# First tile normalised by its rounding, products in another order, turned tiles and table reads moved: one change to an encoder block

## The chip, the core and the metric

The kernel runs on one core of a Trainium2 chip. The metric is the device time of one execution in microseconds. Five engines work side by side, each through its own queue in order: TensorE (PE: products and transposes through the array), VectorE (DVE), ScalarE (ACT), GpSimd (POOL) and SyncE (SP, which here issues loads and stores). They meet at semaphores only. A transfer started by SP, ACT or POOL runs on the 16 DMA engines of the core.

## The reference

Two batches (512 and 1024 tokens, 1024 channels, float32) pass through one layer with shared weights:

```python
def _layer(x, norm_g, w_in, b_gate, dw_w, dw_b, ln_g, ln_b, w_pw_a, rpb, w_o_b, w_out):
    h = _rmsnorm(x, norm_g)
    proj = h @ w_in                                  # 1024 x 9216
    a_val, a_glu, z_a, q, k, v, z_b, g_logits = jnp.split(proj, ...)
    y_a = (_conv_module(a_val, a_glu, dw_w, dw_b, ln_g, ln_b) * jax.nn.silu(z_a)) @ w_pw_a
    attn = _neighbourhood_attention(q, k, v, rpb)    # 16 heads, windows of 8 x 16 on a grid
    y_b = (attn * jax.nn.silu(z_b)) @ w_o_b
    gates = jax.nn.sigmoid(g_logits + b_gate)
    merged = g_a * y_a + g_b * y_b
    return x + merged @ w_out                        # then a last _rmsnorm with final_g
```

`_rmsnorm` multiplies by the reciprocal root of the mean square and by a weight for each channel.

## The kernel before

All products are float32 made from three products of a rounded type: each operand is split into a high part (rounded) and a low part (the rest), and high x low, low x high and high x high are summed in PSUM. The high part of a weight piece s is written by ScalarE (`split_hi`, semaphore `w_hi`), its low part by VectorE (`split_lo`, `w_lo`). `xs` holds the transposed, normalised input: 8 rows of 128 channels (k), two parts, 1536 tokens, that is 12 tiles of 128 tokens (t).

**Phase 1** (the first 82 us) makes `xs` and, at the same time, the first half of v, one group of 24 products for each tile (`token_group`, end counted in `g_done`). For tile t, ScalarE squares it and sums (`square`, `sq_ok`); VectorE turns the sum into a mean (`mean_square_x`, `ms_ok`); GpSimd takes the power -1/2 (`rstd_ok`). Tiles 0 to 4 are then normalised on VectorE (`normalise`, `xn_ok`) and transposed on TensorE (`h_t`, eight transposes, which stand in the middle of the group before). Tiles 5 to 11 are "shuffled": VectorE normalises them in four pieces and transposes them in blocks of 32 (`turn`, `xr_ok`), SP writes them to memory (`x_d`, four stores, `x_out`) and reads them back (`x_back`). From either source ScalarE writes the high half-tiles (`h_hi`, `x_hi`) and VectorE the low ones (`h_lo`, `x_lo`). A group waits for the low halves of its tile. ScalarE evacuates each group (`take_v`) and stores it. Each engine's order is written out by hand: on ScalarE, in step t, the squares to come, `h_hi(t+1)`, `take_v(t)`; on VectorE, in step t, the mean of tile t+3, `h_lo(t)`, `normalise(t+1)` for the early tiles, `turn(t+3)`. For tile 0 the norm weight is first spread over the partitions by a product with a row of ones into PSUM (`ng_ps`), which `normalise(0)` reads.

SP's queue in phase 1: tiles and weight pieces, then tile loads and shuffles in turn, then the mask (1.5 MB), the parameters and the next weight pieces.

**Phase 2** (up to about 1319 us) is a loop over 8 head pairs (`unit`), with six to eight weight tiles of three groups each, the scores and values of the attention between them, and the taps of the convolution on VectorE. Each unit's attention result `tb` (128 x 1536) goes to memory (`tb_d`); probabilities go out and come back through `p_d` (`load_probs`, semaphores `p_in`).

**Phase 3** reads the seven results of the earlier pairs back (`load_tb`, `tbs_in`; the last is still in place) and refills `xs` from them, in three token chunks of 512 (`refill_hi` on ScalarE, `refill_lo` on VectorE, 8 rows each), while TensorE does the last groups of the last unit. Then follow 24 groups with `w_o_b`, 24 with `w_pw_a` and 24 with `w_out`. After each of the first 48, VectorE forms gate times product and frees the bank (`gate(e)`, line 1419 for the first 24); two banks `pg` alternate, so group g + 2 waits for the release of group g.

Of the kernel before, what the change touches and what calls it, by code (L numbers as in the profile page):

```python
# [24 lines left out]
F32 = mybir.dt.float32  # L25
# [72 lines left out]
EARLY = 11  # L98
SHUFFLED = 5
# [71 lines left out]
def build(nc, x_prompt, x_sample, norm_g, w_in, b_gate, dw_w, dw_b, ln_g, ln_b, w_pw_a, rpb,  # L171
          w_o_b, w_out, final_g, masks, y_prompt, y_sample):
    with ExitStack() as ctx:
# [42 lines left out]
        xn = work[:, 11520:11520 + 2 * D].rearrange("p (s d) -> p s d", s=2)  # L216
        msk32 = work[:, 11520:11520 + MASKLEN]
        grow = work[0:1, 15680:15680 + D]
        onerow = work[0:1, 16704:16704 + P]
# [17 lines left out]
        q_hi, k_hi = qk[:, 0, :], qk[:, 1, :]  # L237
        idle_ws = ws[:, 2:4].rearrange("p s h d -> p (s h d)")
# [68 lines left out]
        x_hi, x_lo = sem("x_hi"), sem("x_lo")  # L307
        w_ld = [sem(f"w_ld{i}") for i in range(2)]
        w_ld2 = [sem(f"w_ld2{i}") for i in range(2)]
        ng_in, gr_in, ng_ps = sem("ng_in"), sem("gr_in"), sem("ng_ps")  # L310
# [15 lines left out]
        tbs_in, c_in = sem("tbs_in"), [sem(f"c_in{k}") for k in range(KT)]  # L326
# [13 lines left out]


# [89 lines left out]
        def _(sp):  # L431
# [19 lines left out]
            sp.dma_start(ngb, norm_g[0:1, :].to_broadcast([P, D])).then_inc(ng_in, 16)  # L451
            for s in range(2, 4):
                piece_s(s, w_rows(w0, C_V * P, s))
            for t in range(2, 8):
                load_x(t)
            for s, c in ((S_A, C_A), (S_GLU, C_GLU)):
                piece_s(s, w_tile(w0, c * P))
            def shuffle_x(t):
# [3 lines left out]
                for a in range(4):  # L462
                    src = xn[32 * a:32 * a + 32, t % 2, :].rearrange("p (g n) -> p g n", g=4)
                    sp.dma_start(spot[a], src).then_inc(x_out, 16)  # L464
# [65 lines left out]
            def load_tb(k):  # L530
                sp.dma_start(home(k), tb_d[k]).then_inc(tbs_in, 16)
# [56 lines left out]
            load_tb(6)  # L588
            sp.wait_ge(pv_done, BLOCKS * PAIRS)
# [56 lines left out]
        def _(pool):  # L646
            nc.gpsimd.memset(ident[:], 0.0).then_inc(const_ok, 1)
            nc.gpsimd.memset(half, -0.5).then_inc(const_ok, 1)
            nc.gpsimd.memset(onerow, 1.0).then_inc(const_ok, 1)
            pool.wait_ge(const_ok, 3)  # L650
# [76 lines left out]
        def _(act):  # L727
# [128 lines left out]
            def refill_hi(phase, n, src_of, scale, ks=range(KT)):  # L856
# [3 lines left out]
                for k in ks:  # L860
# [8 lines left out]
            def refill_tb(n):  # L869
                if n == 0:  # L870
                    act.wait_ge(tbs_in, 16 * 7)
                    act.wait_ge(o_out, NCH * PAIRS)
# [231 lines left out]
        def _(dve):  # L1104
# [8 lines left out]
            def refill_lo(phase, n, src_of, scale, ks=range(KT)):  # L1113
                for k in ks:
                    dve.wait_ge(x_hi, 24 * phase + KT * n + k + 1)
# [10 lines left out]
            def normalise(t):  # L1126

                dve.wait_ge(rstd_ok, t + 1)
                if t == 0:
                    for hf in range(2):  # L1130
                        dve.wait_ge(ng_ps, hf + 1)
                        x = xt[:, 0, chunk(hf)]
                        nc.vector.scalar_tensor_tensor(x, x, rstd[:, 0:1], pS[hf][:], ALU.mult, ALU.mult).then_inc(xn_ok, 1)
# [6 lines left out]
            def turn(t):  # L1140
# [5 lines left out]
                dst = xn[:, t % 2, :].rearrange("p (g k i) -> p k g i", g=4, k=KT)  # L1146
# [5 lines left out]
                nc.vector.transpose(xn[:, t % 2, :], xn[:, t % 2, :]).then_inc(xr_ok, 1)  # L1152

            def h_lo(t, hf):
                dve.wait_ge(x_hi, 2 * t + hf + 1)
# [7 lines left out]
            split_s(0)  # L1163
            h_lo(0, 0)
# [580 lines left out]
```

## Time and profile before

| | us |
|---|---|
| median of 3 runs | 1743.12 |
| lowest, highest | 1741.56, 1745.41 |
| the profiled execution | 1739.94 |
| its span | 1738.1 |
| TensorE busy | 1726.1 (99%) |
| VectorE busy | 1162.3 (67%) |
| ScalarE busy | 466.8 (27%) |
| GpSimd busy | 200.2 (12%) |

The busy time of TensorE counts a product from its issue to its modelled end, so that it says that work was there, not at which rate it ran; the rate is read from the start times of a run of products. The timelines give start, length, engine, line, operation and, in brackets, how long the engine had been idle and what released it. A row with x24 merges 24 instructions.

### The profile page before, as it was taken

To read this page: it belongs to the slowest core of one execution; us is meant where nothing else is said; L and a number is where in the kernel's file an instruction comes from. 1 tells how busy PE (TensorE), PEld (TensorE's weight loads), DVE (VectorE), ACT (ScalarE), POOL (GpSimd) and SP (SyncE) were. 2 spreads that over 40 slices of the span, in tenths; PEclk is the share of its full clock that TensorE was granted. 3 is DMA by queue.
4 is the path that set the end of the run, shared out by engine and by line. 5 is a ranking of instruction groups with operands and counts; after the bars stand their busy time and mean duration, and the time that the engine had idled before them with its cause. 6 is when DMAs were issued, how large, how long until landed. Compare 5 with 4: busy or idle time off the path is not lost.

```text
span 1738.1 us, 24594 instructions
## 1 busy us (share of the span) xinstructions
PE 1726.1 (99%) x8604; PEld 1405.8 (81%) x8604; DVE 1162.3 (67%) x1797; ACT 466.8 (27%) x925; POOL 200.2 (12%) x251
## 2 busy tenths in 40 slices
PE   9999999999999999999999999999999999999998
PEld 7888877788888888888888888888877888888886
DVE  6549255897689489579669948976985755335332
ACT  5411133123122122222222222221334344102222
POOL 1110011011011011101101100210110064000001
PEclk9999999999999999999999999999999999999999
DMA  8751345545435625634543453463467765543223
GB/s 296 244 93 49 94 110 142 157 121 158 127 86 168 169 50 145 173 84 125 167 126 97 133 164 90 121 167 111 115 171 282 256 208 175 192 133 110 74 91 127
DMA packets 299177, 247.56 MB, mean 142 GB/s; under 512 B 117815, under 2 KB 252999, under 8 KB 298988
## 3 DMA queue, kind: packets, MB, share of 16 engines
q1 hardware_dynamic: 246666, 153.04, 32.2%
q10 hardware_dynamic: 48578, 79.97, 13.3%
q0 software_dynamic: 3872, 13.75, 3.2%
q8 instruction: 37, 0.61, 0.1%
q14 instruction: 24, 0.20, 0.0%
HBM read 158.78 MB, written 87.90 MB: 142 GB/s over the span
## 4 chain that ended last, share of the span: by engine, by line
PE 89%; DMA 5%; DVE 2%; SPq 1%; ACT 1%; issue 1%; ACTq 0%; POOL 0%; POOLq 0%; DVEq 0%
PE pg L1523 71%; PE pg L1541 12%; PE pO L1638 3%; PE pS L1621 3%; DMA raw<-in_w_in 1%; DMA x_d<-work 1%; DMA work<-p_d 1%; DMA work<-tb_d 1%; SPq L528 1%; ACT xs L867 0%; DMA p_d<-work 0%; SPq L464 0%; DMA c_d<-work 0%; DVE work L1298 0%; ACT work L764 0%
## 5 line engine op out<-in xcount | busy, mean ns | idle before, releaser
L1523 PE MATMUL pg<-xs,ws 128*128 128x512 f32 x5688 | 1312.0, 391 | 0.8 <-DVE work L1419 0.5
L1523 PEld LDWEIGHTS pg<-xs,ws 128*128 128x128 f32 x5688 | 1062.1, 188 | 232.9 <-issue 11.4
L1214 DVE SCALAR_TENSOR_TENSOR work<-work 128x1551 f32<-128x1551 f32 x240 | 438.5, 1827 | 4.6
L1541 PE MATMUL pg<-ws,xs 128*128 128x512 f32 x1008 | 237.0, 393 | 0.7 <-DVE xs L1157 0.7
L1541 PEld LDWEIGHTS pg<-ws,xs 128*128 128x128 f32 x1008 | 190.4, 189 | 41.6 <-DVE ws L1108 1.0
L680 POOL TENSOR_TENSOR work<-work 128x384 f32<-128x384 bf16 (+1 forms) x72 | 62.3, 866 | 981.1 <-DVE small L1286 968.3
L1286 DVE CUSTOM_DVE_ANT_0 work<-pS,work 128x384 f32<-128x384 f32 (+1 forms) x192 | 88.4, 510 | 114.7 <-PE pS L1621 113.9
L955 ACT ACTIVATE work<-work,small 128x384 f32<-128x384 f32 (+1 forms) x192 | 109.2, 570 | 156.0 <-DVE small L1286 156.0
L1108 DVE TENSOR_TENSOR ws<-raw,ws 128x1024 fp32r<-128x1024 f32 x89 | 110.2, 1239 | 38.5 <-ACT ws L733 38.5
L733 ACT ACTIVATE ws<-raw 128x1024 fp32r<-128x1024 f32 x89 | 93.5, 1053 | 126.3 <-PE pg L1523 98.6
L1298 DVE STREAM_TRANSPOSE work<-work 128x384 f32<-128x384 f32 (+1 forms) x192 | 102.6, 534 | 6.6
L1296 DVE TENSOR_SCALAR work<-work,small 128x384 f32<-128x384 f32 (+1 forms) x192 | 89.6, 467 | 6.8
L930 ACT ACTIVATE work<-pg,work 128x512 f32<-128x512 f32 x48 | 33.0, 687 | 161.4 <-PE pg L1523 161.0
L680 POOL TENSOR_TENSOR work<-work,ws 128x384 f32<-128x384 bf16 (+1 forms) x72 | 64.2, 892 | 75.4 <-DMA ws<-rel_d 75.4
L1638 PE MATMUL pO<-work 128*64 128x128 f32 x1024 | 67.0, 278 | 1.5 <-DMA work<-p_d 1.5
L1638 PEld LDWEIGHTS pO<-work 128*64 128x64 f32 x1024 | 54.8, 136 | 15.5 <-issue 12.2
L1423 DVE SCALAR_TENSOR_TENSOR work<-qk,pg 128x512 f32<-128x512 f32 x24 | 16.5, 686 | 73.1 <-PE pg L1523 73.1
L1240 DVE SCALAR_TENSOR_TENSOR work<-work 128x512 f32<-128x512 f32 x24 | 16.3, 681 | 65.0 <-ACT work L919 51.6
L1493 DVE TENSOR_TENSOR work<-pg,work 128x512 f32<-128x512 f32 x23 | 15.9, 691 | 60.0 <-PE pg L1541 60.0
L1116 DVE SCALAR_TENSOR_TENSOR xs<-work,xs 128x512 fp32r<-128x512 f32 x69 | 42.8, 686 | 9.7 <-ACT xs L867 9.7
L1246 DVE TENSOR_TENSOR ws<-pg,qk 128x512 fp32r<-128x512 f32 x24 | 16.5, 689 | 46.6 <-ACT qk L821 46.6
L821 ACT ACTIVATE qk<-pg 128x512 fp32r<-128x512 f32 x24 | 14.4, 598 | 116.7 <-PE pg L1523 108.9
(111 smaller groups left out, 905.8 us busy)
## 6 DMA issues: line engine op xcount, KB each, us to landing
raw<-in_w_in SPq DMA_DIRECT2D x70, 512.0 KB, 4.6
p_d<-work SPq DMA_DIRECT2D x256, 96.0 KB, 2.1
work<-p_d ACTq DMA_DIRECT2D x64, 384.0 KB, 5.1
work<-v_d SPq DMA_DIRECT2D x128, 96.0 KB, 2.7
p_d<-work SPq DMA_DIRECT2D x128, 64.0 KB, 1.9
work<-p_d ACTq DMA_DIRECT2D x32, 256.0 KB, 4.4
v_d<-work ACTq DMA_DIRECT2D x24, 256.0 KB, 2.1
za_d<-work ACTq DMA_DIRECT2D x24, 256.0 KB, 2.1
```

What stands on the lines that cost most here:

```text
L680: nc.gpsimd.tensor_tensor(bt[:, 2 * (kd % 2) + h, 0:nk].rearrange("p (g c w) -> p g c w", g=4, w=BAND), mask[:, KIND_OFF[kd]:KIND_OFF[kd] ...
L733: nc.scalar.activation(wt(s, 0), raw_of(s), ACT.Copy).then_inc(w_hi, 1)
L955: nc.scalar.activation(t, t, ACT.Exp, scale=-1.0, bias=mn[:, x:x + 1], accum_out=rsum[:, x:x + 1]).then_inc(p_exp, 1)
L1108: nc.vector.tensor_tensor(wt(s, 1), raw_of(s), wt(s, 0).bitcast(F32), ALU.subtract).then_inc(w_lo, 1)
L1214: nc.vector.scalar_tensor_tensor(cv[:, 0:CLEN], u[:, k:k + CLEN], cur[:, k:k + 1], cv[:, 0:CLEN], ALU.mult, ALU.add).then_inc(tap_ok, 1)
L1286: nc.vector.tensor_tensor_reduce(out=head_of(tt, b, h), in0=pS[x][:, 0:nk], in1=bt[:, 2 * (kind_of(b) % 2) + h, 0:nk], scale=1.0, scalar=3 ...
L1296: nc.vector.tensor_scalar(t, t, rinv[:, x:x + 1], None, ALU.mult).then_inc(p_ok, 1)
L1298: nc.vector.transpose(t, t).then_inc(tr_done, 1)
L1523: last = nc.tensor.matmul(pg[b][:], wt(s, wpart)[:, k * P:(k + 1) * P], xs[:, k, xpart, chunk(n)], start=(k == 0 and wpart == 1), stop=(k ...
L1541: last = nc.tensor.matmul(pg[b][:], xs[:, k, xpart, t * P:(t + 1) * P], wt(s0 + k // 2, wpart)[:, chunk(k % 2)], start=(k == 0 and xpart = ...
L1621: mm = nc.tensor.matmul(pS[buf(b, h)][:, 0:nk].rearrange("p (g c w) -> p g c w", g=4, w=BAND), q, k, start=qpart is q_lo, stop=kpart is k_ ...
L1638: mm = nc.tensor.matmul(pO[s % 2][rows, j * P:(j + 1) * P].rearrange("p (a q) -> p a q", a=4), vb[:, SEG_RG[s] + c, j, rows], p[:, c], sta ...
```

## The change

1. **First tile.** `normalise(0)` multiplies by the power alone. The norm weight is transposed into a column for each k (eight small transposes, `gc_ps`, `gcol`), and ScalarE and VectorE multiply by it while they write high and low parts of tile 0, in pieces of 128 columns. Small products with the identity (`warm`) stand between the transposes. GpSimd makes the low part of weight piece 0.
2. **First two groups** (`first_groups`): products with high weight parts first, those with low weight parts one piece later; tile 1 is woven in.
3. **Squares and turns.** The square of tile 5 stands behind `take_v(1)` on ScalarE; from tile 6 on `turn` stands ahead of `h_lo` of the tile three before it on VectorE.
4. **SP queue.** Weight pieces 2 and 3 go ahead of the broadcast of the norm weight; the mask goes ahead of the shuffles of tiles 8 to 11.
5. **Last reads.** All reads of `tb_d` wait for the last probabilities; the weight piece between them goes behind five of them; the first chunk's refill takes its rows in the order `TB_ORDER`, and each waits for its own read.
6. **First gate.** `gate(0)` stands behind the first three rows of the last refill instead of behind all eight.

```diff
+TB_ORDER = (3, 4, 5, 2, 6, 7, 0, 1)
...
             load_x(1)
-            sp.dma_start(ngb, norm_g[0:1, :].to_broadcast([P, D])).then_inc(ng_in, 16)
             for s in range(2, 4):
                 piece_s(s, w_rows(w0, C_V * P, s))
+            sp.dma_start(ngb, norm_g[0:1, :].to_broadcast([P, D])).then_inc(ng_in, 16)
...
-            for t in range(NT - 5, NT):
-                shuffle_x(t)
+            shuffle_x(7)
             sp.wait_ge(w_lo, 4)
             sp.dma_start(msk32, masks).then_inc(mask_in, 16)
+            for t in range(8, NT):
+                shuffle_x(t)
...
                 sp.wait_ge(qk_done, BLK * PAIRS)
+                for n in range(2):
+                    sp.wait_ge(p_in[n], 96 * PAIRS)
                 load_tb(3)
...
-            piece_y(S_YB + 1)
-            for n in range(2):
-                sp.wait_ge(p_in[n], 96 * PAIRS)
             sp.wait_ge(bias_ok, 18 * PAIRS)
             load_tb(5)
...
             load_tb(6)
+            piece_y(S_YB + 1)
             sp.wait_ge(pv_done, BLOCKS * PAIRS)
...
+                if t == 1:
+                    pool.wait_ge(w_hi, 1)
+                    pool.wait_ge(xn_ok, 2)
+                    nc.gpsimd.tensor_tensor(wt(0, 1), raw_of(0), wt(0, 0).bitcast(F32), ALU.subtract).then_inc(w_lo, 1)
...
+                if t == 0:
+                    act.wait_ge(gc_ok, 1)
+                    for k in range(4 * hf, 4 * hf + 4):
+                        nc.scalar.activation(xs[:, k, 0, 0:P], pH[k // 2][:, k % 2 * P:(k % 2 + 1) * P], ACT.Copy,
+                                             scale=gcol[:, k:k + 1]).then_inc(x_hi if k % 4 == 3 else x0_hi, 1)
+                    return
...
             for t in range(NT):
-                for n in range(t + (2 if t < 2 else 4), min(t + (3 if t < 1 else 5), NT)):
-                    square(n)
+                if t == 1:
+                    square(3)
+                    square(4)
+                elif t >= 2 and t + 4 < NT:
+                    square(t + 4)
                 if t + 1 < NT:
                     for hf in range(2):
                         h_hi(t + 1, hf)
+                    if t == 0:
+                        square(2)
                     take_v(t)
+                    if t == 1:
+                        square(5)
...
-                        nc.vector.scalar_tensor_tensor(x, x, rstd[:, 0:1], pS[hf][:], ALU.mult, ALU.mult).then_inc(xn_ok, 1)
+                        nc.vector.tensor_scalar(x, x, rstd[:, 0:1], None, ALU.mult).then_inc(xn_ok, 1)
...
             for t in range(1, NT):
-                for n in range(t + (1 if t < 3 else 3), min(t + (2 if t < 2 else 4), NT)):
-                    mean_square_x(n)
+                if t == 2:
+                    mean_square_x(3)
+                    mean_square_x(4)
+                elif t >= 3 and t + 3 < NT:
+                    mean_square_x(t + 3)
+                if 3 <= t < NT - 3:
+                    turn(t + 3)
                 for hf in range(2):
                     h_lo(t, hf)
+                if t == 1:
+                    mean_square_x(2)
                 if t + 1 < SHUFFLED:
                     normalise(t + 1)
-                if 2 <= t < NT - 3:
-                    turn(t + 3)
+                if t == 2:
+                    mean_square_x(5)
+                    turn(5)
...
                 if last:
-                    refill_tb(2)
+                    refill_tb(2, range(3))
...
+            gate(0)
+            refill_tb(2, range(3, KT))
...
+            def warm(n):
+                for _ in range(n):
+                    nc.tensor.matmul(pg[1][:, 0:P], ident[:], ident[:], start=True, stop=True)
...
+                by_hi(0)
+                by_hi(1)
+                by_lo(0)
+                by_hi(2)
+                by_lo(1)
+                h_t(1)
+                by_hi(3)
+                by_lo(2)
+                pe.wait_ge(x_hi, 3)
+                passes(1, range(4), 0, 0)
+                by_lo(3).then_inc(g_done, 1)
+                pe.wait_ge(x_hi, 4)
+                passes(1, range(4, 8), 0, 0)
+                pe.wait_ge(x_lo, 3)
+                passes(1, range(4), 1, 0)
+                passes(1, range(4), 0, 1)
+                h_t(2)
+                pe.wait_ge(x_lo, 4)
+                passes(1, range(4, 8), 1, 0)
+                passes(1, range(4, 8), 0, 1).then_inc(g_done, 1)
```

VectorE's queue in steps 2 to 4 of phase 1, before. Line 1123 is the mean, 1157 the low halves, 1138 `normalise`, 1149 and 1152 the turn:

```order
L1138 SCALAR_TENSOR_TENSOR work<-work,small 128x1024 [waits rstd_ok]
L1149 SCALAR_TENSOR_TENSOR work<-work,small 128x256 [waits rstd_ok]
L1149 SCALAR_TENSOR_TENSOR work<-work,small 128x256 x3
L1152 STREAM_TRANSPOSE work<-work 128x1024 [waits xp_ok]
L1123 TENSOR_SCALAR small<-small 128x1 [waits sq_ok]
L1157 TENSOR_TENSOR xs<-pS,xs 128x4x128 [waits x_hi] x2
L1138 SCALAR_TENSOR_TENSOR work<-work,small 128x1024 [waits rstd_ok]
```

The same place now (1150 the mean, 1190 the low halves, 1164 `normalise`, 1175 and 1178 the turn):

```order
L1164 SCALAR_TENSOR_TENSOR work<-work,small 128x1024 [waits rstd_ok]
L1150 TENSOR_SCALAR small<-small 128x1 [waits sq_ok]
L1175 SCALAR_TENSOR_TENSOR work<-work,small 128x256 [waits rstd_ok]
L1175 SCALAR_TENSOR_TENSOR work<-work,small 128x256 x3
L1178 STREAM_TRANSPOSE work<-work 128x1024 [waits xp_ok]
L1150 TENSOR_SCALAR small<-small 128x1 [waits sq_ok]
L1175 SCALAR_TENSOR_TENSOR work<-work,small 128x256 [waits rstd_ok]
L1175 SCALAR_TENSOR_TENSOR work<-work,small 128x256 x3
L1178 STREAM_TRANSPOSE work<-work 128x1024 [waits xp_ok]
L1190 TENSOR_TENSOR xs<-pS,xs 128x4x128 [waits x_hi] x2
```

Two turns, of tiles 5 and 6, now stand ahead of the low halves of tile 3, where one stood before, and the mean of tile 5 ahead of the first.

ScalarE's queue from the high halves of tile 1 on, before (764 the squares, 772 the high halves, 785 and 788 `take_v`):

```order
L785 ACTIVATE work<-pg 128x512 [waits g_done]
L788 DMA v_d<-work 128x512 [waits g_out0]
L764 ACTIVATE work,small<-work 128x1024 [waits sq_ok,x_in3]
L764 ACTIVATE work,small<-work 128x1024 [waits sq_ok,x_in4]
L764 ACTIVATE work,small<-work 128x1024 [waits sq_ok,x_in5]
L772 ACTIVATE xs<-pO 128x4x128 [waits ht_ps] x2
L785 ACTIVATE work<-pg 128x512 [waits g_done]
```

and now (775, 790, 803 and 806):

```order
L803 ACTIVATE work<-pg 128x512 [waits g_done]
L806 DMA v_d<-work 128x512 [waits g_out0]
L775 ACTIVATE work,small<-work 128x1024 [waits sq_ok,x_in3]
L775 ACTIVATE work,small<-work 128x1024 [waits sq_ok,x_in4]
L790 ACTIVATE xs<-pO 128x4x128 [waits ht_ps] x2
L803 ACTIVATE work<-pg 128x512 [waits g_done]
L806 DMA v_d<-work 128x512 [waits g_out1]
L775 ACTIVATE work,small<-work 128x1024 [waits sq_ok,x_in5]
```

The square of tile 5 (`x_in5`) moved behind the evacuation of group 1.

## Rows read from the trace of the kernel before

**Rows 1.** The page's busy table: engine, busy us, share of the span, instructions

```profile
PE 1726.1 (99%) x8604; PEld 1405.8 (81%) x8604; DVE 1162.3 (67%) x1797; ACT 466.8 (27%) x925; POOL 200.2 (12%) x251
```

**Rows 2.** TensorE's waits, whole span: us in total, times, longest us

```profile
PE pO L1638 <- DMA work<-p_d: 1.5, 3, 0.6
...
PE pg L1523 <- DVE work L1419: 0.5, 1, 0.5
PE pg L1523 <- ACT work L813: 0.3, 1, 0.3
```

**Rows 3.** Timeline, the start: start us, us, engine, line, operation, [idle before]

```profile
6.08 0.55 POOL L656 TENSOR_TENSOR small<-small 128x1 f32<-128x1 f32 x1 [4.43 <-DVE small L1123]
6.67 1.41 DVE L1133 SCALAR_TENSOR_TENSOR work<-work,small,pS 128x512 f32<-128x512 f32 x2 [0.67 <-POOL small L656]
...
7.47 1.97 PE L1557 MATMUL pO<-ident,work 128*128 128x128 f32 x8 [0.94 <-DVE work L1133]
...
8.63 0.60 ACT L772 ACTIVATE xs<-pO 128x512 fp32r<-128x512 f32 x1 [1.60 <-PE pO L1557]
...
10.09 5.46 PE L1541 MATMUL pg<-ws,xs 128*128 128x512 f32 x12 [0.65 <-DVE xs L1157]
...
16.59 5.74 PE L1541 MATMUL pg<-ws,xs 128*128 128x512 f32 x24
```

**Rows 4.** GpSimd grouped by line and shape: busy us, mean ns | idle before

```profile
L715 POOL TENSOR_TENSOR work<-work 128x512 f32<-128x512 f32 x24 | 31.7, 1322 | 2.7 <-DMA work<-za_d 2.1
```

**Rows 5.** Timeline, end of group 1 to end of group 2, all engines

```profile
22.95 5.77 PE L1541 MATMUL pg<-ws,xs 128*128 128x512 f32 x24
...
24.19 0.19 ACT L764 ACTIVATION_READ_ACCUMULATOR work<-work 128x1 f32 x1
...
24.64 0.55 POOL L656 TENSOR_TENSOR small<-small 128x1 f32<-128x1 f32 x1 [0.70 <-DVE small L1123]
...
25.98 0.60 ACT L785 ACTIVATE work<-pg 128x512 f32<-128x512 f32 x1 [0.64 <-PE pg L1541]
...
27.05 1.07 ACT L764 ACTIVATE work<-work 128x1024 f32<-128x1024 f32 x1 [0.47 <-ACT work L785]
27.29 1.67 DVE L1149 SCALAR_TENSOR_TENSOR work<-work,small 128x256 f32<-128x256 f32 x4
...
28.99 1.25 DVE L1152 STREAM_TRANSPOSE work<-work 128x1024 f32<-128x1024 f32 x1
...
30.19 1.27 DVE L1157 TENSOR_TENSOR xs<-pS,xs 128x512 fp32r<-128x512 f32 x2
...
32.38 0.60 ACT L785 ACTIVATE work<-pg 128x512 f32<-128x512 f32 x1 [2.10 <-PE pg L1541]
```

**Rows 6.** ScalarE grouped by line and shape, the high halves of shuffled tiles

```profile
L772 ACT ACTIVATE xs<-work 128x512 fp32r<-128x512 f32 x14 | 8.0, 620 | 2.7 <-DMA work<-x_d 2.7
```

**Rows 7.** Stretches: us, busy of each engine, granted clock, DMA share, GB/s

```profile
1302.00:1309.00 7.00, 7.00 (x42) 5.71 (x39) 6.96 (x6) 0.69 (x1) 0.00 (x0) 1.00 0.95 309
1309.00:1328.00 19.00, 17.96 (x91) 13.39 (x90) 2.08 (x3) 4.18 (x7) 0.00 (x0) 1.00 1.04 379
1732.00:1736.50 4.50, 0.00 (x0) 0.00 (x0) 1.71 (x6) 2.03 (x6) 0.55 (x1) 1.00 0.22 74
```

**Rows 8.** The chain that ended last, start us, us, what (95 to 101 us)

```profile
87.85 10.32 DMA raw<-in_w_in
```

**Rows 9.** Timeline around the last probabilities and the first gate

```profile
1301.18 1.53 PE L1638 MATMUL pO<-work 128*64 128x128 f32 x24
...
1302.64 8.50 PE L1523 MATMUL pg<-xs,ws 128*128 128x512 f32 x36
...
1313.86 5.76 PE L1523 MATMUL pg<-xs,ws 128*128 128x512 f32 x24
...
1320.82 1.06 ACT L733 ACTIVATE ws<-raw 128x1024 fp32r<-128x1024 f32 x1 [0.47 <-ACT work L930]
...
1344.47 5.73 PE L1523 MATMUL pg<-xs,ws 128*128 128x512 f32 x24 [0.50 <-DVE work L1419]
```

More of the change, by code:

```diff
@@ L325, in build @@
         p_in = [sem(f"p_in{n}") for n in range(2)]
-        tbs_in, c_in = sem("tbs_in"), [sem(f"c_in{k}") for k in range(KT)]
+        tbs_in = [sem(f"tbs_in{k}") for k in range(KT - 1)]
+        c_in = [sem(f"c_in{k}") for k in range(KT)]
         g_in = [sem(f"g_in{i}") for i in range(3)]
@@ L339, in build, with first_part @@
         y_out = [sem(f"y_out{i}") for i in range(4)]
+        def first_part(whole, part, k):
+            return (whole, k // 4 + 1) if k % 4 == 3 else (part, k // 4 * 3 + k % 4 + 1)
         def split_of(a):
@@ L859, in refill_hi @@
                 act.wait_ge(g_done, g_next - NCH + n + 1)
-                for k in ks:
+                for k in TB_ORDER if (phase, n) == (1, 0) else ks:
+                    if phase == 1 and n == 0:
+                        if k == KT - 1:
+                            act.wait_ge(o_out, NCH * PAIRS)
+                        else:
+                            act.wait_ge(tbs_in[k], 16)
                     if phase == 2:
@@ L1552, in h_t @@
                     pe.wait_ge(xn_ok, t + 2 if t else hf + 1)
-                    if 2 * t + hf >= 4:
+                    if t == 1:
+                        pe.wait_ge(x_lo, 2)
+                    elif t:
                         pe.wait_ge(x_lo, 2 * t + hf - 3)
                     for k in range(4):
-                        last = nc.tensor.transpose(pH[(2 * t + hf) % 4][:, k * P:(k + 1) * P],
+                        spot = pH[2 * hf + k // 2][:, k % 2 * P:(k % 2 + 1) * P] if t == 0 else (
+                            pH[(2 * t + hf) % 4][:, k * P:(k + 1) * P])
+                        last = nc.tensor.transpose(spot,
@@ L1558, in h_t, with first_groups, passes, by_hi @@
                                                    xt[:, t % 8, (4 * hf + k) * P:(4 * hf + k + 1) * P], ident[:])
                     last.then_inc(ht_ps, 1)
+            def warm(n):
+                for _ in range(n):
+                    nc.tensor.matmul(pg[1][:, 0:P], ident[:], ident[:], start=True, stop=True)
+            def first_groups():
+                def passes(t, ks, xpart, wpart):
+                    for k in ks:
+                        if t == 0 and wpart == 0:
+                            pe.wait_ge(*first_part(*((x_lo, x0_lo) if xpart else (x_hi, x0_hi)), k))
+                        last = nc.tensor.matmul(pg[t][:], xs[:, k, xpart, t * P:(t + 1) * P],
+                                                wt(k // 2, wpart)[:, chunk(k % 2)],
+                                                start=(k, xpart, wpart) == (0, 0, 0),
+                                                stop=(k, xpart, wpart) == (KT - 1, 0, 1))
+                    return last
+                def by_hi(s):
+                    pe.wait_ge(w_hi, s + 1)
+                    passes(0, (2 * s, 2 * s + 1), 0, 0)
+                    passes(0, (2 * s, 2 * s + 1), 1, 0)
+                def by_lo(s):
+                    pe.wait_ge(w_lo, s + 1)
+                    return passes(0, (2 * s, 2 * s + 1), 0, 1)
+                by_hi(0)
[18 more added lines that the diff above has]
+                passes(1, range(4, 8), 0, 1).then_inc(g_done, 1)
@@ L1567, in params @@
                 last.then_inc(par_ps, 1)
-            pe.wait_ge(const_ok, 4)
-            for k in range(4):
-                nc.tensor.transpose(pg[1][:, k * P:(k + 1) * P], ident[:], ident[:])
+            pe.wait_ge(const_ok, 3)
+            warm(3)
             pe.wait_ge(gr_in, 16)
-            for hf in range(2):
-                nc.tensor.matmul(pS[hf][:], onerow, grow[:, chunk(hf)], start=True, stop=True).then_inc(ng_ps, 1)
+            for k in range(KT):
+                mm = nc.tensor.transpose(pS[0][:, k:k + 1], grow[:, k * P:(k + 1) * P], ident[0:1, 0:1])
+                if k == KT - 1:
+                    mm.then_inc(gc_ps, 1)
+                if k % 2:
+                    warm(1)
+            warm(1)
             h_t(0)
-            for t in range(NT):
+            first_groups()
+            for t in range(2, NT):
                 token_group(t, 0, t, 0, True, t + 1 if t + 1 < SHUFFLED else None)
```

55 lines of the change are left out of this document (31 added, 24 removed).

## The prediction, made before the changed kernel ran

> **What bounds the kernel now.** I read the busy table first: the matmul row is busy for 1726.1 us of a 1738.1 us span [rows 1], so a time can only change where TensorE starts, stands idle, or runs at its lower clock. The second view is the list of waits of TensorE [rows 2]: from the first product to the tail it waits 1.5 us for probabilities, 0.5 us for the first gate and 0.3 us for an evacuation. The third is the timeline of the start [rows 3]: the first product stands at 10.09, its twelve take 5.46 us (about 0.43 us each), while 24 from 16.59 take 5.74 us (0.23 us each). The clock column prints 1.00 for both, but the rate says that the first twelve ran at 1.2 GHz and the later ones at 2.4 GHz. All the kernel before can still give is therefore some 2 us of waits, the 10 us ahead of the first product and about 3 us of slow clock. What the change can take is open: it moves work on VectorE ahead of work for which TensorE must wait.
>
> **Part 1, the first tile.** The normalisation no longer needs the norm weight from PSUM; it starts at 6.67 as before, since the chain load, square, power is untouched [rows 3]. A tensor-by-scalar of 512 costs about 0.6 us (estimate from the 0.70 of each of the two it replaces), so the transposes start at 7.33 instead of 7.47; the eight take 8 x 0.213 = 1.7 us at the low clock and end at 9.04. ScalarE writes the high parts as four pieces of 128 columns: by the 0.60 of a 512 piece, with some 0.14 of it fixed, about 0.25 each, the first done at 8.75. The first product needs only that and the high weight part, so it stands at 9.04, 1.05 us earlier. VectorE no longer splits the first weights; GpSimd does, at 1.32 us for 128x512 [rows 4] some 2.6 us for 128x1024, so it ends near 10.6, when the pass that reads it (after eight products, 12.5) has not come. ScalarE is now the long pole: pieces to 9.35, weights 1 to 10.4, pieces to 11.25, square to 12.5, weights 2 to 13.55. The third pair of rows waits for these: 0.25 us idle.
> From 9.04 to the end T of the second token group stand 48 products and 16 transposes, 12.8 us at the high clock. If the clock rises as long after the first product as before (6.2 us), T is 24.8 against 22.95 + 12 x 0.23 = 25.7 [rows 5]: a gain of 0.9 us. If it rises where it rose before, near 16.25, the gain is 0.5; if it is high by 12.8 or from the first product on, ScalarE's chain limits it to 1.7 to 2.1. I take 0.9 and keep 0.5 to 2.1.
>
> **Part 2, the turned tiles; the large term.** Two things are moved. The square of tile 5 goes behind the evacuation of group 1 on ScalarE, and each turn (four pieces and a transpose, tiles 6 to 11) goes ahead of the low halves of the tile three before it, for which TensorE waits. Count from T [rows 5]. The evacuation starts 0.26 after T, the next square 1.07 after that and the rounded mean and power are ready 0.85 after the square's end: T + 3.35. The turn of tile 5 takes 2.95 (27.29 to 30.23): T + 6.3. Only then comes the mean of tile 6, and its power costs 0.7 before the turn may start: T + 7.0, end T + 9.95. The first low half of tile 3, behind it, takes 0.69: T + 10.6. TensorE has finished group 2 at T + 6.35 (24 products and 8 transposes, the distance of the evacuations at 25.98 and 32.38). It waits 4.3 us. Before, this low half was done at 30.9 with 1.3 us to spare.
> The same sum goes on. Group 3 ends at T + 17.0. The turn of tile 7 (13.3 to 16.25) lets the low half of tile 4 through at 16.9, no wait; group 4 ends at 22.5. The square of tile 8 stands behind the evacuation of group 3 (starts 17.3), power ready 20.4, turn to 23.35, low half of tile 5 at 24.05: 1.6 us. For tiles 6 to 8 the same chain (evacuation, square, power, turn, low half: 6.95 us behind the end of the group before last, with one split of 1.06 ahead of it at tile 6) against 5.44 us a group leaves 0.95, 0.65 and 0.95 us. The sum is 8.45 us. A term of 0.3 us more or less in the chain shifts each of the four later waits only in part, so I keep 7.2 to 9.5. What the earlier turns feed, the shuffle through memory, was no wait of TensorE: ScalarE waited 2.7 us in all for it [rows 6], and with TensorE later it is off the path; the shorter shuffle gains nothing.
>
> **Part 3, mask ahead.** The mask (1.5 MB) now stands on the SP queue between the shuffles of tiles 7 and 8. At 379 GB/s [rows 7] it holds the later four back by about 4.1 us; they are needed only at group 9 and later, which part 2 has made 7 us later, so it costs nothing. What it frees is the load that ends the chain at 87.85 + 10.32 [rows 8]; the piece ahead of it starts some 3 us sooner against TensorE and lands without the mask. The wait of 0.3, with 0.1 of restart, goes: 0.4 gained (0 to 0.4). Weights 2 and 3 ahead of the broadcast of the norm weight cost nothing, since the first reader of that waits until 13.7.
>
> **Part 4, last reads.** The two early reads of the table now wait until the last probabilities have landed, so these have the DMA engines for themselves. From 1302.64 to 1313.86 [rows 9] TensorE needs 36 x 0.23 + 1.46 (24 value products, from the row at 1301.18) = 9.8 us and took 11.2: 1.4 us gained. The price: seven reads of 0.79 MB, a weight piece of 0.5 and the stores beside them, 7.2 MB at 379 GB/s, start only near 1309.2, so the last lands near 1328.2. The weight piece, now behind five reads, lands at about 1323.7; ScalarE's split of it stood at 1320.82 and is in front of the refill, which then ends near 1330.5, and the evacuation behind it at 1331.1. TensorE, 1.4 us earlier, wants that bank at 1331.25. I charge 0.3 (0 to 1.5) for this tie.
> **Part 5, first gate** behind three pieces of the last refill instead of eight. It leaves at about 1339.8, TensorE wants the bank at 1342.2, and five pieces of 0.6 stay ahead of TensorE's 0.69 a row. The wait of 0.5, 0.6 with its restart [rows 9], goes.
>
> **The sum** against the profiled execution (1739.94, span 1738.1): -0.9 + 8.45 - 0.4 - 1.4 + 0.3 - 0.6 = +5.4 us. The three timed runs have a median of 1743.12, 3.2 above that execution; I carry the difference over: **1748.5**.
>
> **Rivals.** (a) Only the first wait comes, 4.3 us, because the chain of tiles 8 to 11 is really shorter than two groups (decided if evacuation to low half takes under 5.4 us, where I count 6.95): +1.3, 1744.4. For it: each wait gives the engines behind it slack. Against it: each link is a row. (b) On the other side: the low halves get out in time even at group 3, so that only the gains stay: -0.9 - 0.4 - 1.1 - 0.6 = -3.0, 1740.1 (1738.9 with the largest gain of part 1). It needs the turns of tiles 5 and 6 to end 4.3 us sooner than I count; the time falls below that of before once all waits together stay under 3 us. Its one support is that TensorE had 1.3 us of room at that place; 5.9 us of turns and powers do not fit in it. (c) The idle 4.3 us at group 3 bring the low clock back, and the next 10 or so products cost 0.2 us more each: +2.0, 1750.5. The row against it: after the last product, at 1726.3 plus its drain, the granted clock is still 1.00 from 1732 to 1736.5 [rows 7] with no matmul at all. (d) The refill slips further: if the reads run at the 309 GB/s of the stretch before [rows 7] the piece lands 3.3 us later and TensorE loses about 3: 1751.5.
> On (c), the Trainium skill, "TensorE: Matmul & The Clock Gate", section "Why this matters for your kernels", states that an idle gap between bursts of matmuls puts the clock back to the lower of its levels. By that rule the time is (c)'s. The trace's tail disagrees for a gap of this size, so I give it a small chance.
>
> **How the numbers follow.** Chances: forecast 0.53, (a) 0.15, (b) 0.12, (c) 0.12, (d) 0.08. 0.2% is 3.5 us, about what a measurement of this kernel can tell from no change. The forecast's own range, from -2.1 + 7.2 - 0.4 - 1.4 - 0.6 = +2.7 to -0.5 + 9.5 - 0.9 = +8.1 (with the late refill), is 1745.8 to 1751.2, of which about a fifth is within 0.2%. Case (a) is within it, and (b) is split about evenly between within and faster. So slower 0.62 (0.42 + 0.12 + 0.08), same 0.31, faster 0.07. The range that holds 8 in 10 leaves out (b) and part of (d): 1743.5 to 1751.5.
>
> **What would show it.** The first product near 9.0 and the evacuation of group 1 near 25.0. A wait of TensorE for VectorE's low half near 31 to 35 us of some 4 us, and four smaller ones up to 66 us: this is the step on which all hangs; if the list of waits has under 3 us there, part 2 is wrong. No wait for probabilities, none for the first gate, at most 1 us for the bank near 1331. The prediction fails if VectorE's turns are quicker than their 2.95 us when nothing else asks for SBUF, or if ScalarE reaches the squares sooner than I count.

## The result: 1748.3 us, 0.29% slower

| | before | after |
|---|---|---|
| median (range), 11 executions each | 1743.64 (1739.47 to 1745.41) | 1748.33 (1746.92 to 1749.15) |
| profiled execution, its span | 1739.94, 1738.1 | 1748.33, 1746.4 |

The ratio is 1.0029, with a 95% interval of 1.0019 to 1.0038; the forecast was 1748.5. The two profiles differ by 8.4 us where the medians differ by 4.7, so the profile of before was of an execution well below its median. That matters below.

"Part 1" to "Part 5" are the prediction's: part 1 is items 1 and 2 of the change, part 2 is item 3 (squares and turns), part 3 is item 4 (SP queue), part 4 is item 5 (last reads), part 5 is item 6 (first gate). All ratios are to the kernel before.

TensorE's waits in the changed kernel (us in total, times, longest us), to be set against [rows 2]:

```profile
PE pg L1589 <- DVE xs L1190: 7.2, 5, 4.1
PE pg L1616 <- POOL ident L657: 1.6, 1, 1.6
PE pg L1624 <- ACT ws L744: 1.2, 1, 1.2
PE pg L1571 <- issue: 1.2, 1, 1.2
PE pg L1571 <- DVE work L1471: 0.3, 1, 0.3
PE pO L1744 <- DMA work<-p_d: 0.3, 1, 0.3
```

The new first row is the five waits for VectorE's low halves; the row for probabilities fell from 1.5 to 0.3, that for the first gate is gone, and 1.2 of "issue" is new. The timeline of after, in three pieces (start, group 3 and the groups behind it, tail), with the columns of [rows 3]:

```profile
9.15 3.40 PE L1624 MATMUL pg<-ws,xs 128*128 128x512 f32 x10
...
12.65 2.04 ACT L744 ACTIVATE ws<-work 128x1024 fp32r<-128x1024 f32 x2
...
13.80 1.66 PE L1624 MATMUL pg<-ws,xs 128*128 128x512 f32 x6 [1.25 <-ACT ws L744]
...
24.56 0.60 ACT L803 ACTIVATE work<-pg 128x512 f32<-128x512 f32 x1 [0.97 <-PE pg L1624]
```

```profile
25.63 1.06 ACT L775 ACTIVATE work<-work 128x1024 f32<-128x1024 f32 x1 [0.47 <-ACT work L803]
...
27.63 1.67 DVE L1175 SCALAR_TENSOR_TENSOR work<-work,small 128x256 f32<-128x256 f32 x4 [0.66 <-POOL small L667]
...
29.33 1.25 DVE L1178 STREAM_TRANSPOSE work<-work 128x1024 f32<-128x1024 f32 x1
...
31.28 1.68 DVE L1175 SCALAR_TENSOR_TENSOR work<-work,small 128x256 f32<-128x256 f32 x4 [0.67 <-POOL small L667]
...
32.99 1.25 DVE L1178 STREAM_TRANSPOSE work<-work 128x1024 f32<-128x1024 f32 x1
...
34.16 1.25 DVE L1190 TENSOR_TENSOR xs<-pS,xs 128x512 fp32r<-128x512 f32 x2
...
34.96 4.55 PE L1589 MATMUL pg<-ws,xs 128*128 128x512 f32 x12 [4.09 <-DVE xs L1190]
...
49.91 5.72 PE L1589 MATMUL pg<-ws,xs 128*128 128x512 f32 x24 [1.34 <-DVE xs L1190]
56.34 5.69 PE L1589 MATMUL pg<-ws,xs 128*128 128x512 f32 x24 [0.72 <-DVE xs L1190]
62.86 5.72 PE L1589 MATMUL pg<-ws,xs 128*128 128x512 f32 x24 [0.83 <-DVE xs L1190]
68.81 3.42 PE L1589 MATMUL pg<-ws,xs 128*128 128x512 f32 x14 [0.23 <-DVE xs L1190]
```

```profile
1310.89 8.50 PE L1571 MATMUL pg<-xs,ws 128*128 128x512 f32 x36
...
1320.78 5.78 PE L1571 MATMUL pg<-xs,ws 128*128 128x512 f32 x24
...
1333.93 1.06 ACT L744 ACTIVATE ws<-raw 128x1024 fp32r<-128x1024 f32 x1 [6.65 <-DMA raw<-in_w_o_b]
...
1340.49 0.68 ACT L957 ACTIVATE work<-pg,work 128x512 f32<-128x512 f32 x1
...
1341.27 9.09 PE L1571 MATMUL pg<-xs,ws 128*128 128x512 f32 x39 [1.25 <-issue]
```

In the second piece the moved square of tile 5 (25.63) holds its turn back to 27.63, and this and the turn of tile 6 (31.28 to 34.2) stand ahead of the low halves of tile 3 at 34.16. TensorE starts when the first of these ends. The row at 34.96 also shows what the list of waits can't: its 12 products take 4.55 us, where 12 at full rate take 2.88 (the row at 24.36 of the same trace). The stretches (columns of [rows 7]) say why: eight products ran at a granted clock of 0.50.

```profile
34.88:38.29 3.41, 3.33 (x8) 2.69 (x9) 2.75 (x6) 0.00 (x0) 0.55 (x1) 0.50 0.56 168
```

**The ledger of the two profiles.** Group 1 is evacuated at 24.56 instead of 25.98: -1.4. The five waits are 4.25 + 1.50 + 0.88 + 0.99 + 0.40 = +8.0, each the idle time in brackets and 0.16 us more, since a last product takes 0.39 us in its row where the next one could have started after 0.23. Eight products at the low clock cost 8 x (0.43 - 0.23) = +1.6. The GLU wait of before is gone: -0.4. That is 7.8; by 1310.89 the two stand 8.25 apart (1302.64 before [rows 9]), so 0.4 is spread over differences too small to place. One product group later it is 6.9 (1320.78 against 1313.86 [rows 9]): -1.3 for the probabilities. The bank at 1341.27 costs 1.4, the gate gives 0.7 back, and a wait of 0.5 (VectorE, L1471), ahead of the product at 1488.63, is new. Sum: 8.25 - 1.3 + 1.4 - 0.7 + 0.5 = +8.2, where the spans differ by 8.3.

### The profile page after: what moved, and what is told of

Its sections match the earlier page's. It is cut to its first block, busy times and chain, and to the rows that moved or that the text cites. A ratio compares the mean times of both kernels' runs of the same rounds, so it can differ in the third digit from the quotient of the medians.

```text
span 1746.4 us, 24644 instructions
## 1 busy us (share of the span) xinstructions
PE 1728.0 (99%) x8620; PEld 1408.2 (81%) x8620; DVE 1163.6 (67%) x1803; ACT 467.6 (27%) x931; POOL 203.6 (12%) x251
## 4 chain that ended last, share of the span: by engine, by line
PE 95%; DVE 2%; DMA 1%; ACT 1%; issue 1%; SPq 0%; POOL 0%; ACTq 0%; POOLq 0%; DVEq 0%
PE pg L1571 73%; PE pg L1589 13%; PE pO L1744 4%; PE pS L1727 3%; PE pg L1624 1%; DVE xs L1143 1%; DVE work L1175 0%; DMA c_d<-work 0%; PE pS L1706 0%; DVE work L1178 0%; PE pg L1616 0%; DMA m_d<-work 0%; DMA p_d<-work 0%; SPq L535 0%; DMA work<-p_d 0%
## 5 line engine op out<-in xcount | busy, mean ns | idle before, releaser
L1589 PE MATMUL pg<-ws,xs 128*128 128x512 f32 x960 | 225.8, 392 | 7.2 <-DVE xs L1190 7.2
L1589 PEld LDWEIGHTS pg<-ws,xs 128*128 128x128 f32 x960 | 180.8, 189 | 47.4 <-issue 9.2
```

What stands on the lines that cost most here:

```text
L1589: last = nc.tensor.matmul(pg[b][:], xs[:, k, xpart, t * P:(t + 1) * P], wt(s0 + k // 2, wpart)[:, chunk(k % 2)], start=(k == 0 and xpart = ...
```

## Experiments

The kernel before was timed beside each of these kernels, and its median was then 1742.5 to 1743.4.

**Part 2 alone, on the kernel before** (e7).

```diff
                     take_v(t)
+                    if t == 1:
+                        square(5)
...
+                if 3 <= t < NT - 3:
+                    turn(t + 3)
                 for hf in range(2):
                     h_lo(t, hf)
...
-                if 2 <= t < NT - 3:
-                    turn(t + 3)
+                if t == 2:
+                    mean_square_x(5)
+                    turn(5)
```

> The kernel before with part 2 alone (square of tile 5 behind the evacuation, turns ahead of the low halves); the start, mask, last reads and gate stay as before. My theory: five waits of TensorE for low halves, 8.0 us in all as the changed kernel has them, and a stretch of slow products behind the first (1.7 us): 1743.1 + 9.7 = 1752.8; at least 1751. The rival (the waits come only because the new first tile brings TensorE to these places 1.4 us earlier): the first wait is 1.4 us shorter, about 2.8, and the clock stays up: 1743.1 + 6.6 - 1.4 = 1748.

Measured 1749.67 (1747.37 to 1750.02), ratio 1.0036 (1.0021 to 1.0051). Its waits and stretches:

```profile
PE pg L1556 <- DVE xs L1164: 7.9, 6, 4.1
```

```profile
36.45:39.86 3.41, 3.41 (x10) 2.64 (x9) 2.75 (x7) 0.00 (x0) 0.55 (x1) 0.50 0.69 217
```

The waits and the slow products are there without any other part: they come from part 2. The rival that needs the earlier start falls: its first wait would have been 2.8 us, and it is 4.1. But I had expected 1752.8, and the median is 3 us lower, although its profiled span (1748.2) is 10.1 above that of before. Again the first profile of before is too low a base.

**Both halves of part 2, one at a time** (e3: square of tile 5 back ahead; e2: turns back behind).

```diff
+                    square(5)
...
-                    if t == 1:
-                        square(5)
...
+                    mean_square_x(5)
...
-                    mean_square_x(5)
```

> The changed kernel with only the square and mean of tile 5 put back to their old places; the turns stay ahead of the low halves. Theory T: the turn of tile 5 starts 1.2 us after group 1 instead of 3.35, so the wait at group 3 shrinks from 4.3 to about 2.2 us; the four later waits (3.8 us) stay. If the clock fell because TensorE stood idle for so long, it stays up now: time 1748.3 - 2.1 - 1.7 = 1744.5; if it falls all the same, 1746.2. Rival S: all five waits go, 1739 or less.

1747.26 (1746.39 to 1748.86), ratio 1.0031; I had expected 1744.5, or 1746.2 with the slow products. The first wait fell from 4.09 to 2.25 us of idle time, as expected. But the later waits stayed or grew, and the clock, which had stayed up behind the wait of 2.25, fell after the one of 1.87 (0.83 in the changed kernel):

```profile
34.38 3.00 PE L1588 MATMUL pg<-ws,xs 128*128 128x512 f32 x12 [2.25 <-DVE xs L1189]
...
61.81 13.46 PE L1588 MATMUL pg<-ws,xs 128*128 128x512 f32 x51 [1.87 <-DVE xs L1189]
```

```profile
63.29:66.70 3.41, 3.41 (x10) 2.63 (x9) 2.80 (x5) 0.00 (x0) 0.00 (x0) 0.50 0.51 150
```

Its chain leads to the mask: the stores of tile 8, issued behind it, land after 8.27 us, VectorE waits for them ahead of a turn, and the low half for which TensorE waits stands behind that turn.

```profile
58.14 1.67 DVE L1174 SCALAR_TENSOR_TENSOR work<-work,small 128x256 f32<-128x256 f32 x4 [2.19 <-DMA x_d<-work]
```

The other half (e2) has the square as in the changed kernel and the turns behind the low halves:

```diff
-                if 3 <= t < NT - 3:
-                    turn(t + 3)
...
+                if 3 <= t < NT - 3:
+                    turn(t + 3)
```

> The changed kernel with only the turns put back behind the low halves; the square and mean of tile 5 stay behind the evacuation of group 1. Theory T: the turn of tile 5 still ends 6.3 us after group 1, and the low half of tile 3 directly behind it 7.0 us after, where TensorE is ready at 6.35: one wait of about 0.65 us, none later, no fall of the clock. Time 1739.3. Rival S (the late square is what costs, the order of the turns little): a wait of over 2 us stays at group 3 and the time stays above 1743.

1748.01 (1745.45 to 1749.70), ratio 1.0028. The expectation failed by 9 us, and the rival S has the time right but not the cause: it wanted over 2 us at group 3, and that gap did shrink, to 0.66. One wait of 6.8 us stands further on, at group 8, and the chain that ends in it has the stores of tile 8, issued behind the mask:

```profile
66.77 7.56 PE L1589 MATMUL pg<-ws,xs 128*128 128x512 f32 x20 [6.76 <-DVE xs L1190]
```

```profile
52.27 9.09 DMA x_d<-work
...
61.38 3.87 DMA work<-x_d
```

**All of part 2 undone** (e1: the edits of e2 and e3 together; its expectation calls this part 3 of the change) leaves the mask's move by itself.

> The changed kernel with part 3 of the change undone: squares 3, 4 and 5 together again ahead of the high halves of tile 2, each turn behind the low halves. Theory T (the turns and the square of tile 5 cost TensorE about 8 us of waits, and the idle gap at group 3 another 1.7 us of low clock): the five waits for low halves of phase 1 (7.2 us in the list of waits) are gone, no product after 16 us runs at 0.43 us, and the time falls by 8.0 + 1.7 = 9.7 us against the changed kernel, to 1738.6. Rival R1 (the cost is in the new first groups or in the last reads): at most 2 us less, 1746 or more. Rival R2 (without the early turns the shuffled tiles come late, since the mask now stands ahead of four of them): new waits for tiles 8 to 11 of 2 to 4 us, 1741 to 1743.

1743.48 (1741.47 to 1745.16), ratio 1.0003 (0.9995 to 1.0012): rival R2, the mask holding the shuffled tiles (expected at 1741 to 1743). Its timeline from 46 us and its chain of waits there (start, us, what):

```profile
46.67 0.43 SPq L480 DMA_DIRECT2D work<-in_masks  x1
47.15 1.96 SPq L470 DMA_DIRECT2D x_d<-work  x4
...
62.20 1.15 ACT L790 ACTIVATE xs<-work 128x512 fp32r<-128x512 f32 x2 [5.46 <-DMA work<-x_d]
```

```profile
48.65 9.60 DMA x_d<-work
...
58.26 3.92 DMA work<-x_d
...
63.70 0.68 PE pg L1588
```

The stores of tile 8 are issued 0.5 us behind the mask's 1.5 MB and land 9.6 us later; in the kernel before, the stores of the same tiles take 3.5 to 4.6. TensorE waits 3.8 us at group 8, and from 63.80 to 67.21 it runs at 0.50. In e2, which differs only in the late square, these stores start 3.6 us later still (50.73 for 47.15).

**The mask: put back, in two surroundings** (e6: e1 with the mask behind all shuffles; e9: the changed kernel with only this).

```diff
-            shuffle_x(7)
+            for t in range(7, NT):
+                shuffle_x(t)
             sp.wait_ge(w_lo, 4)
             sp.dma_start(msk32, masks).then_inc(mask_in, 16)
-            for t in range(8, NT):
-                shuffle_x(t)
```

> The changed kernel with part 2 undone (squares of tiles 3 to 5 together, turns behind the low halves, as before) and part 3 undone as well (the mask behind all shuffled tiles). The same without the mask's move took 1743.5 and showed one wait of TensorE of 3.9 us from 59.5 on and nine slow products behind it (1.8 us). M (the mask's 1.5 MB on SP's queue made this wait): wait and slow products go, the mask's old wait of 0.4 at the GLU groups returns: 1743.5 - 3.9 - 1.8 + 0.4 = 1738.2, and the load-back of tile 8 comes some 5 us after its stores instead of 11. N (the wait has another cause, the shuffle being late by itself): 1743.5 within 1 us, the wait at 59.5 still over 2 us.

> The changed kernel with only the mask put back behind all shuffled tiles. My prediction's reading (the mask ahead costs nothing once part 2 has made TensorE late): 1748.3, up to 0.4 more for the mask's wait at the GLU groups, the waits of 1.5, 0.9, 1.0 and 0.4 us from 48 to 69 unchanged. The rival (the mask's 4 us make the later of these waits): those from 55 on go, 1748.3 - 2.3 = 1746.0.

e9: 1748.15 (1747.44 to 1749.63): in the changed kernel the mask's place is worth nothing, and all five waits of part 2 stay (the last two are 0.36 and 0.72 us, where they were 0.83 and 0.23). There is no wait at the GLU groups (the first groups of the next stage, near 100 to 108 us) in e9, and none in e7, though the mask is behind the shuffles in both. e6: 1742.15 (1738.29 to 1743.93), ratio 0.9992. The wait at 59.5 went as expected. The time did not, 1742.15 for 1738.2, since a wait of 1.7 us came at the GLU groups, where I had allowed 0.4, and ten slow products behind it:

```profile
PE pg L1569 <- ACT work L836: 1.7, 1, 1.7
```

```profile
98.00:101.20 3.20, 1.45 (x13) 0.96 (x12) 1.38 (x2) 2.01 (x4) 2.17 (x4) 1.00 0.96 87
101.20:104.60 3.40, 3.40 (x10) 2.63 (x9) 1.62 (x3) 0.96 (x2) 0.00 (x0) 0.50 0.81 66
```

Neither half of part 2 was run with the mask behind all shuffles, so how the 8 us divide between the late square and the early turns is not shown: in e2 and e3 the mask is mixed in.

**The mask ahead, alone on the kernel before** (e11, with the shuffle's buffers where the changed kernel has them).

> The kernel before with part 3 alone: the mask between the shuffles of tiles 7 and 8 (and the buffers of the shuffle where the changed kernel has them, without which the mask would overwrite them). My theory now: the low half of tile 8 comes too late, a wait of 3 to 4 us near 61 to 64, slow products behind it (1.8), the 0.4 at the GLU groups gone: +4 to +5.5, 1747.5 to 1749. The prediction's reading (the mask costs nothing) gives 1743.0 (-0.4).

1744.23 (1741.97 to 1746.61), ratio 1.0006 (0.9995 to 1.0018). TensorE waits 5.2 us for low halves, 4.5 of them at one place, and a longer stretch is slow:

```profile
PE pg L1542 <- DVE xs L1158: 5.2, 2, 4.5
```

```profile
62.94:69.77 6.83, 5.44 (x13) 4.36 (x14) 4.95 (x9) 2.67 (x5) 0.00 (x0) 0.50 0.68 215
```

The mechanism is the one expected, the median is not: +0.8 instead of +4 to +5.5. So the move may also take 3 to 4 us away from a usual execution of before, where the first profile showed 0.4. The next two runs look for it.

**The kernel before, profiled again** (b_again), and **one load moved in it** (e12).

> The kernel before once more, for a second profile: its executions lie from 1738 to 1748. Theory P: what differs is where the clock rises and falls; a second profile has the same waits of TensorE as the first, and another point of the clock's rise or a stretch of low clock somewhere, 1.7 us for each stretch of 3.4. Rival: the waits themselves differ (a transfer that lands late).

This execution took 1742.91, near the median. It has the wait that the first profile lacked:

```profile
100.03 0.68 PE L1565 MATMUL pS<-ident,work 36*128 36x36 f32 x8
102.51 1.86 PE L1523 MATMUL pg<-xs,ws 128*128 128x512 f32 x7 [1.80 <-ACT work L813]
```

Its chain leads back to the third weight piece of these loads (91.33 + 9.47), that to the split of the piece that stood behind the mask, and the mask to shuffles that ended 2.9 us later than in the first profile (its issue at 72.59 instead of 69.65). Both theories were partly right: the waits differ, and so does the clock. Over the 83 executions of before that ran beside the experiments, by mean granted clock: 1.000, median 1740.6 (10 of them); 0.999, 1742.5 (23); 0.998, 1743.5 (43); 0.997 or less, 1746.1 (7). The first profile was of the first kind.

```diff
+            piece_s(S_V2, w_rows(w0, C_V * P + CH, 0))
             sp.wait_ge(w_lo, 4)
             sp.dma_start(msk32, masks).then_inc(mask_in, 16)
...
-            for s in range(S_V2, S_V2 + 2):
-                piece_s(s, w_rows(w0, C_V * P + CH, s - S_V2))
+            piece_s(S_V2 + 1, w_rows(w0, C_V * P + CH, 1))
```

> The kernel before with one move alone: the first weight piece of the next stage (512 KB) is issued ahead of the mask instead of behind it. The second profile of the kernel before has a wait of 1.8 us at 100.5 at the end of the chain of these loads, where the first had 0.3. Theory: most executions of the kernel before have this wait of about 2 us, some with slow products behind it (1.7); without it the time is 2 us lower in the median, 1741.4, and no wait stands from 98 to 103. Rival: the wait is rare and the median stays at 1743.4, or the later mask makes a wait of the same size.

1738.93 (1737.44 to 1741.07), ratio 0.9982 (0.9972 to 0.9991): 3.6 us below before, where I had expected 2, and no execution of ten has a clock under 0.999. The product that waited runs on without a gap:

```profile
97.99 0.68 PE L1565 MATMUL pS<-ident,work 36*128 36x36 f32 x8
98.60 5.73 PE L1523 MATMUL pg<-xs,ws 128*128 128x512 f32 x24
```

So a usual execution of before pays for its mask with a wait of some 2 us at the GLU groups. That the rest of the 3.6 us is slow products behind this wait is likely from the clocks of the executions, but no trace of before shows it: in b_again the clock stayed up.

**The tail piece** (e8: e6 with `piece_y(S_YB + 1)` ahead of the seven reads).

> As the kernel with parts 2 and 3 undone, and the first weight piece of the tail back ahead of the seven reads (it was behind five of them). Theory: the bank of the product near 1331 comes free in time, so that the stall of 0.9 us there (1.4 in the changed kernel) goes: 0.9 us below the kernel with parts 2 and 3 undone, about 1737.3. Rival: the piece now delays the reads of the table, the refill starts no sooner and the stall stays: the same time as that kernel, 1738.2.

1739.27 (1737.92 to 1743.47), ratio 0.9984 (0.9973 to 0.9995); the expected 1737.3 rested on 1738.2 for e6, which took 1742.15. The stall ahead of the product at 1335.61 (1.35 us in e6) is gone: it was the weight piece behind the reads. For the rest of the 2.9 us under e6 the two profiles show the clock: this one has the same GLU wait (1.9 us), yet it did not fall behind it.

```profile
101.20:104.60 3.40, 3.40 (x16) 2.80 (x16) 1.78 (x3) 1.13 (x2) 1.02 (x2) 1.00 0.88 59
```

Sixteen products here, ten in the row of e6.

**Both loads and one square** (e10: e8, the piece ahead of the mask as in e12, and `square(5)` ahead of `take_v(1)` instead of with squares 3 and 4).

> As the last kernel with parts 2 and 3 undone and the first tail piece early, with two more moves: the square of tile 5 behind the high halves of tile 2 but ahead of the evacuation of group 1 (so that the gap of 0.85 us at 24.12 goes), and the first weight piece of the next stage issued ahead of the mask instead of behind it (so that the wait of 1.9 us at 98.9, which is for the third piece of that chain of loads, goes). Theory: both waits and the slow products that one of them can bring go; 1739.3 - 0.85 - 1.9 = 1736.5, no wait of TensorE over 0.5 us between 14 and 300. Rival: the mask, now 1.4 us later, holds VectorE back and a wait of some 1.5 us comes at the GLU groups in place of the old one: 1738.

1737.90 (1736.61 to 1739.15), ratio 0.9964 (0.9952 to 0.9976), for an expected 1736.5: better than both kernels, by 5.5 and 10.4 us. The GLU wait is gone and none came in its place. Its waits from the first product on are the 1.4 for the third pair of weights and these:

```profile
PE pO L1743 <- DMA work<-p_d: 0.6, 1, 0.6
PE pg L1588 <- DVE xs L1189: 0.3, 1, 0.3
```

It keeps parts 1 and 5, and part 4 without the late weight piece, and no execution of seven has a clock under 0.999.

**TensorE kept busy through the wait** (e4: 18 small identity products ahead of group 3).

```diff
+                if g == 3:
+                    warm(18)
```

> The changed kernel with 18 small products of the identity with itself ahead of group 3, into the bank that the group then clears, where TensorE otherwise stands idle for 4.3 us; they take 18 x 0.22 = 4.0 us at the high clock. It separates the clock from the wait. Theory T: group 3 starts at the same time, and its first eight products run at 0.23 instead of 0.43 us: 1.7 us less than the changed kernel, 1746.6, and the granted clock shows no fall near 35 us. Rival: the fall is not caused by the idle time, the eight products stay slow, 1748.3.

1753.97 (1752.27 to 1756.95), ratio 1.0064. The clock stayed up at group 3:

```profile
30.00:36.00 6.00, 6.00 (x45) 5.56 (x44) 5.30 (x10) 1.75 (x3) 0.55 (x1) 1.00 0.49 131
```

But it fell at 63.5 and at 1350.3 instead, 3.4 us each time, the first time behind a wait of 2.17 us that was 0.83 in the changed kernel. And "issue" rose from 1.2 to 5.5 us:

```profile
PE pg L1571 <- issue: 5.5, 6, 1.8
```

```profile
490.37 0.84 PE L1571 MATMUL pg<-xs,ws 128*128 128x512 f32 x3 [0.70 <-issue]
...
638.61 0.63 PE L1571 MATMUL pg<-xs,ws 128*128 128x512 f32 x2 [0.82 <-issue]
```

The longest of the six, 1.8 us at 1348.90, is the tail's wait for its bank, 1.25 in the changed kernel. The other five are new: 0.68 to 0.82 us, 3.7 in all, once in each of five of the loop's eight turns (490, 639, 787, 935 and 1083 us). The loop's own instructions are unchanged; what is ahead of them is longer. That their code lies elsewhere and is fetched late is argued, not shown.

## Why the prediction was right, and where it was not

The time came out within 0.2 us, but partly because two errors of about 3 us cancelled: against the first profile I had +5.4 where it was +8.3, and I carried 3.2 us over to the median that the changed kernel does not pay. The first error is for 2.7 of its 2.9 us the slow products (+1.6), the bank (+1.1), the new wait near 1488 (+0.5) and 0.4 that is not placed, less what part 1 gained more (0.5) and part 2 cost less (0.4). The prediction's steps on parts 1, 2, 4 (the probabilities) and 5 were right as mechanisms; that the whole met the median within 0.2 us is in part luck.

- **Part 1**: gain 1.4 taken as 0.9, inside its bounds. First product at 9.15 (9.04 predicted). The two normalisations take 0.44 each, not 0.6, but small products queued ahead of the transposes held those until 7.54. ScalarE was the long pole as said: its square starts at 11.61 and its splits of weights 2 and 3 at 12.65, close to my sum. TensorE's wait for it is dearer (1.25, where I had 0.25) because TensorE came sooner: its clock rose at 10.98, where in before it rose at 16.25 and I had counted on 6.2 us behind the first product. The clock's own moment then matters little: in e1, where it rose at 9.18, the product that waits for ScalarE starts at 13.79, and here at 13.80.
- **Part 2**: right in place, order and size, 4.25, 1.50, 0.88, 0.99, 0.40 for 4.3, 1.6, 0.95, 0.65, 0.95. e7 has them with this part alone.
- **Part 3**: "it costs nothing" holds only behind the whole of part 2 (e9). By itself the mask's place makes a wait of 3.8 to 4.5 us (e1, e11). Two of my numbers were off: tile 8, the first behind the mask, is wanted at group 8 and not at 9, and its stores took 6 us longer, not 4.1. The gain of 0.4 is not the mask's in this kernel either: with the mask back (e9) the GLU wait stays away, since part 2 has made TensorE late for it too. And its size was that of a lucky execution [rows 8]; in b_again it is 1.8 us, and its removal is worth 3.6 in the median (e12). I had bounded it by the one trace, 0 to 0.4.
- **Part 4**: 1.3 gained for 1.4. The tie at the bank was the mis-sized term: 1.4 us where I charged 0.3 of 0 to 1.5, and named at most 1 as the sign. The piece landed at 1333.9 and its split, the bias and eight refills stand ahead of the evacuation at 1340.49. e8 shows the cause.
- **Part 5**: right, 0.7 for 0.6.
- **Rival (c)** happened on top of the forecast: the clock fell behind the 4.1 us wait and cost 1.6 (I had 2.0, at a chance of 0.12). My row against it was the tail, where the granted clock still read 1.00 with no matmul [rows 7]. That row ends at 1736.5, and the next stretch of the same trace has the fall (the last product ends at 1731.7):

```profile
1736.60:1738.10 1.50, 0.00 (x0) 0.00 (x0) 0.00 (x0) 0.00 (x0) 0.00 (x0) 0.50 0.33 110
```

  So the tail was no evidence that idle time leaves the clock alone: the clock stayed up for 4.9 us there and then fell. The Trainium skill, "TensorE: Matmul & The Clock Gate", section "Why this matters for your kernels", says that idle gaps between bursts put the clock back; this trace agrees (34.88 to 38.29 at 0.50). Waits of 2.25 (e3) and 1.9 us (e8) left it up, and it fell behind shorter ones (1.87 us in e3, 1.75 in e6).
- **The carry-over**: the 3.2 us between profile and median were no constant overhead. A good part of them is the GLU wait, which the changed kernel doesn't have because part 2 makes TensorE late for it; e7, with part 2 alone, doesn't have it either and lies 6.2 us above before in the median, though 10.1 in the profiles. The rest, slow products behind that wait, no trace of before shows. The changed kernel's own profile lies on its median.

## What to carry to other kernels

An order change is priced by what the moved work stands in front of: here a 2.95 us turn ahead of a 0.7 us low half for which TensorE waits. A part that is free in one order can be the bound in another (the mask), so try it in both. When the profiled execution is below its median, find which wait the others have before carrying the difference over: one profile is one draw of every transfer near the critical path.

## What the runs showed of the hardware

- The granted clock fell in or just behind every one of the six TensorE waits of 3.8 us or more (4.1 in the changed kernel, e7 and e9, 3.8 in e1, 4.5 in e11, 6.8 in e2). Of seven later waits of 1.7 to 2.3 us it fell behind four (1.87 in e3, 1.75 in e6, 2.17 and 1.80 in e4) and stayed up behind three (2.25 in e3, 1.92 in e8, 1.80 in b_again). So nearly the same wait at the same place (e6, e8) costs nothing more or six products' time, some 1.4 us.
- Two profiles of before have the clock rise at 16.25 and at 15.35 with the same work ahead. In all five profiles with the old start it rises between 12.90 and 16.25, and in the nine with the new start, which has small products in between, from 9.04 to 12.32.
- Small stores queued behind a 1.5 MB load landed 9.6 us after their issue (e1; 9.1 in e2, 8.3 in e3) instead of 3.5 to 4.6.
- Instructions added ahead of a loop came with a stall of 0.7 to 0.8 us in five of its eight turns (e4).
